# Sparse attention and routed experts on eight cores: instruction orders from a list scheduler, double-bank exponentials, and experts whose matrix products alternate

## The chip, the cores and the metric

The kernel runs on one Trainium2 chip with all 8 cores at work. Each core computes one of the eight batch elements, from its own copy of the inputs to its own slice of the output, and the cores exchange nothing. The metric is device time in microseconds (us) of the slowest core. The engines are named as the profile names them: PE (TensorE, the matrix products; PEld is its weight load), ACT (ScalarE), DVE (VectorE), POOL (GpSimd) and SP (SyncE, which here only issues transfers). Cores 0 to 3 form die 0, cores 4 to 7 die 1.

## The reference

One layer of a streaming encoder over 2048 frames plus 16 leading meta tokens, width 1024. What matters here is cut out:

```python
rel = relu(einsum('bqhd,bsd->bqhs', qi, ik))            # 8 small index heads, 32 wide
score = einsum('bqhs,bqh->bqs', rel, qw)                # one index score per key
score = where(admissible, score, -inf)
_, sel = top_k(score, 256)                              # the 256 best keys of each query
logits = einsum('bqhc,bqkc->bqhk', qa, c_sel) * SCALE   # 8 heads against shared latent keys
p = softmax(logits)                                     # over the chosen keys alone
o_lat = einsum('bqhk,bqkc->bqhc', p, c_sel)
o = einsum('bqhc,chd->bqhd', o_lat, w_uv)
...                                                     # gates, pooling branch, output projection
hg = silu(einsum(u, w_gate)) * einsum(u, w_up)          # 32 experts, two of them per token
y = y + einsum(hg * gate, w_down)
```

## The kernel before, in words

A core's work falls into six stages, one after the other: reading x, normalising and projecting it (0 to 130 us); the sparse attention (130 to 689); the gated merge of the two branches (689 to 860); output projection and routing (860 to 985); the experts (985 to 1250); the weighted sum of expert outputs and the last norm (1250 to 1344). The change touches the second and the fifth.

**Attention.** The queries are cut into 16 tiles of 128. Tile `p` of the plan is query block `ORDER[p]`, and it sees 16 + 128 (ORDER[p] + 1) keys; the order is 0, 2, ..., 14, 15, 13, ..., 1, so the tiles grow to 2064 keys at p = 8 and shrink again. For one tile:

- `score` items (L981 on): for a pair of index heads and a chunk of at most 512 keys, PE makes two products into two PSUM banks (L988), ACT takes the relu of each (L1088), PE adds both up in bank 7 with diagonal weights (L1000), and after four pairs ACT copies the chunk's scores out (L1095).
- the search (L1188 to L1204): instead of a sort, 16 rounds of bisection. In each, DVE counts the keys above a trial threshold (L1195), and POOL moves the threshold in two small operations (L946, L950). Then DVE writes a mask of 0 and -30000 (L1204). Two tiles are searched at a time, so that DVE counts one while POOL moves the other.
- `query`, `absorb`, `bound`, `shift`: the queries in latent space, their absolute values (DVE, L1153) and an upper bound of the logits (L1159 on).
- `mask` (L1036): the mask is turned by PE, four key blocks at a time, and copied out by DVE (L1182).
- `attend` steps, 304 in all, one for each key block and each half of the heads: PE writes 128 keys x 512 (four heads' queries) logits (L1047) and adds the mask to them (L1049); ACT takes the exponential (L1117) into one of four tiles; PE multiplies keys by exponentials into bank 4 (L1057, keys stationary) and a matrix of ones by exponentials into bank 5 (L1058), which gives the sums. After a half, ACT copies bank 4 (L1124), takes the logarithm of bank 5 (L1125) and exp(-x) of that (L1127), and POOL multiplies the two (L897).
- `convert`: in between, POOL issues 96 transfers that turn the expert weights from f32 into bf16 in DRAM (L905, L908).

What sets the order is `attend_plan`: one list, in which attend steps of tile p are blended in proportion with the score items of tile p + 4, the queries and masks of tile p + 1 and the searches of tiles p + 2 and p + 3. Every engine walks this one list and does its own part of each entry, in that order. PSUM banks 0, 1, 2, 3 and 6 are handed out in turn, whoever asks.

**Experts.** Rows of the tokens are gathered from DRAM by POOL's indirect transfers (L1667, three for each two experts), turned by PE (`pe_turn`, L1718) and copied out by ACT (L1786) and DVE (L1838). For expert x, PE does gate and up, 32 products of 192 columns (L1746); ACT takes silu (L1800), DVE the product (L1852). Then PE does the down products of expert x - 1: first for 128 rows, then for 64 rows (L1765), both through banks 6 and 7, which ACT (L1809) and DVE (L1862) empty; POOL scatters the rows back (L1675, L1682). SP loads the weights of expert x + 4 when gate and up of expert x are done. A conversion waits for the eighth before it (`CONV_DEEP`).

## Time and profile before

| | us |
|---|---|
| three runs, median | 1349.6 (1346.31 to 1356.95) |
| the profiled execution, whole | 1345.76 |
| its slowest core (core 1), first to last instruction | 1343.9 |
| of it: attention | 559 (130 to 689) |
| of it: gated merge, projection and routing | 171 and 125 |
| of it: experts | 265 (985 to 1250) |
| of it: last stage | 94 |

Busy time over the whole span, from the page: PE 1032.6 us (77%), DVE 775.2 (58%), ACT 741.0 (55%), POOL 525.0 (39%). These shares are means over stages that have different limits, so the sections below read each stage by itself. Matmuls are pipelined, and the busy time of PE counts each one's whole passage; the distance from the start of one to the start of the next is what a matmul costs in a full queue.

### The profile page before, as it was taken

What the parts mean: (1) busy time and instruction counts of PE and PEld (TensorE: products, weight loads), DVE (VectorE), ACT (ScalarE), POOL (GpSimd) and SP (SyncE); (2) the same over time, 40 slices, a digit from 0 to 9 for tenths busy, and PEclk for the clock granted to TensorE, in tenths of its full rate; (3) what the DMA queues carried; (4) which work ended last, traced back from release to release, by engine and by line L of the source; (5) the groups of instructions that cost most, each with busy time, mean ns of one, the idle gap of its engine ahead of it and who ended that gap; (6) DMA issues with size and microseconds to landing.
All of it is one profiled execution on the core that took longest, in us unless ns stands there. A gap on an engine that the chain in (4) does not pass through costs nothing.

```text
span 1343.9 us, 22825 instructions; the slowest of 8 cores (1316.3 to 1343.9 us)
## 1 busy us (share of the span) xinstructions
PE 1032.6 (77%) x6606; PEld 534.7 (40%) x6606; DVE 775.2 (58%) x1267; ACT 741.0 (55%) x1382; POOL 525.0 (39%) x924
## 2 busy tenths in 40 slices
PE   2886688899998999999879999897456877778100
PEld 2543233334333444444434444353343545555000
DVE  3656488999999886776414334356612322223595
ACT  5835478889888888888842222265122433333243
POOL 1047677665555555667620000022033233332122
PEclk9988679899999999999989999998678888989655
DMA  9503345577968798877983020263258789998795
GB/s 211 126 1 56 50 78 79 95 105 103 109 95 104 109 109 104 106 105 96 121 162 50 11 32 1 74 225 110 71 193 281 229 275 290 300 275 245 237 332 225
DMA packets 72143, 187.51 MB, mean 140 GB/s; under 512 B 16694, under 2 KB 28470, under 8 KB 65872
## 3 DMA queue, kind: packets, MB, share of 16 engines
q0 software_dynamic: 49136, 87.35, 39.7%
q1 hardware_dynamic: 18272, 86.05, 21.0%
q10 hardware_dynamic: 4608, 12.58, 2.3%
q8 instruction: 59, 0.97, 0.3%
q14 instruction: 68, 0.56, 0.2%
HBM read 222.93 MB, written 88.08 MB: 231 GB/s over the span
## 4 chain that ended last, share of the span: by engine, by line
PE 54%; ACT 11%; issue 10%; DVE 8%; DMA 5%; POOL 5%; another core or an unknown queue 3%; ACTq 1%; POOLq 0%; DVEq 0%; SPq 0%
PE ps L1268 8%; PE ps L1746 6%; PE ps L1765 5%; PE ps L1000 5%; PE ps L1057 4%; PE ps L1047 4%; DMA R<-y_rows 4%; PE ps L1049 3%; PE ps L1058 3%; PE ps L988 3%; PE ps L1620 3%; DVE R L1195 2%; PE ps L1257 2%; PE ps L1262 2%
## 5 line engine op out<-in xcount | busy, mean ns | idle before, releaser
L1195 DVE TENSOR_SCALAR_CACHE_REDUCE R<-R 128x272 bf16<-128x272 f32 (+14 forms) x240 | 336.7, 1422 | 68.5 <-POOL R L950 66.6
L1117 ACT ACTIVATE R<-ps,R 128x512 bf16<-128x512 f32 x304 | 209.9, 694 | 45.0 <-PE ps L1049 35.0
L1088 ACT ACTIVATE R<-ps 128x400 bf16<-128x400 f32 (+14 forms) x352 | 158.8, 516 | 34.8 <-PE ps L988 33.9
L946 POOL TENSOR_SCALAR R<-R 128x1 f32<-128x1 f32 x240 | 82.7, 344 | 136.1 <-DVE R L1195 133.4
L1057 PE MATMUL ps<-R 128*128 128x512 bf16 x304 | 117.1, 385 | 22.6 <-ACT R L1125 22.0
L1047 PE MATMUL ps<-R 128*128 128x512 bf16 x304 | 117.7, 387 | 2.5 <-DVE R L1159 2.0
L1049 PE MATMUL ps<-R 128*128 128x512 bf16 x304 | 117.3, 386 | 0.0
L1058 PE MATMUL ps<-R 128*128 128x512 bf16 x304 | 117.1, 385 | 0.0
L1268 PE MATMUL ps<-R 128*128 128x512 bf16 x512 | 116.0, 380 | 0.0
L1000 PE MATMUL ps<-R 128*128 128x400 bf16 (+14 forms) x352 | 104.0, 369 | 13.6 <-ACT R L1095 6.6
L1287 DVE TENSOR_TENSOR R<-R,ps 128x512 f32<-128x512 f32 x64 | 43.9, 688 | 117.9 <-ACT R L1277 85.3
L950 POOL TENSOR_SCALAR R<-R 128x1 f32<-128x1 f32 x225 | 89.1, 396 | 40.0 <-POOL R L946 39.7
L1746 PE MATMUL ps<-R 128*128 128x192 bf16 x1024 | 95.6, 255 | 8.5 <-issue 7.8
L1746 PEld LDWEIGHTS ps<-R 128*128 128x128 bf16 x1024 | 87.5, 101 | 23.7 <-issue 22.9
L1675 POOL DMA_INDIRECT y_rows<-R x32 | 31.8, 993 | 151.9 <-DVE R L1862 95.2
L1765 PE MATMUL ps<-R 128*128 128x512 bf16 (+1 forms) x256 | 82.6, 437 | 9.8 <-ACT R L1809 9.2
L1852 DVE TENSOR_TENSOR R<-R,ps 128x384 bf16<-128x384 f32 x32 | 17.7, 555 | 116.3 <-PE ps L1746 58.3
L988 PE MATMUL ps<-R 32*128 32x400 bf16 (+14 forms) x352 | 69.8, 365 | 14.8 <-DVE R L1182 7.9
L1718 PE MATMUL ps<-R 128*128 128x128 bf16 x384 | 33.0, 242 | 56.7 <-ACT R L1786 46.0
L1786 ACT COPY R<-ps 128x1024 bf16<-128x1024 bf16 x32 | 30.9, 1016 | 81.4 <-remote 46.6
L1268 PEld LDWEIGHTS ps<-R 128*128 128x128 bf16 x512 | 50.2, 98 | 60.9 <-issue 0.8
L1809 ACT COPY R<-ps 128x512 f32<-128x512 f32 x64 | 37.4, 584 | 63.2 <-PE ps L1765 63.2
(205 smaller groups left out, 1879.2 us busy)
## 6 DMA issues: line engine op xcount, KB each, us to landing
R<-expert_bf SPq DMA_DIRECT2D x32, 1024.0 KB
R<-x SPq DMA_DIRECT2D x32, 512.0 KB, 5.6
expert_bf<-w_eg POOLq DMA_DIRECT2D x32, 512.0 KB, 7.2
expert_bf<-w_eu POOLq DMA_DIRECT2D x32, 512.0 KB, 7.1
expert_bf<-w_ed POOLq DMA_DIRECT2D x32, 512.0 KB, 7.1
R<-expert_bf SPq DMA_DIRECT2D x32, 512.0 KB
R<-y_rows SPq DMA_DIRECT2D x16, 1024.0 KB, 28.3
out<-R ACTq DMA_DIRECT2D x16, 512.0 KB, 11.3
```

What stands on the lines that cost most here:

```text
L988: pe.matmul(banks[bk][:, 0:c1 - c0], lhsT=iqT_all[32 * a_:32 * a_ + 32, g_, 128 * j:128 * (j + 1)], rhs=ikT[32 * a_:32 * a_ + 32, c0:c1], ...
L1000: last = pe.matmul(banks[PSS][:, 0:c1 - c0], lhsT=diag2[p % 2][:, h, :], rhs=rbuf[RBUF_OF[key]][:, 0:c1 - c0], start=(h == 0), stop=(h == 7))
L1047: pe.matmul(banks[bk][:, 0:512], lhsT=cnT[:, kc0:kc0 + 128], rhs=qabs2[p % 2][:, 4 * q:4 * q + 4, :], start=True, stop=False)
L1049: pe.matmul(banks[bk][:, 0:512], lhsT=ident_bf, rhs=mrow, start=False, stop=True).then_inc(full.sem, 1)
L1057: pe.matmul(banks[ACC_O][:, 0:512], lhsT=ckeys[:, KEYS[p][ci], :], rhs=pT[g % 4], start=first, stop=last)
L1058: pe.matmul(banks[ACC_S][:, 0:512], lhsT=ones_bf, rhs=pT[g % 4], start=first, stop=last).then_inc(value.sem, 1)
L1088: act.activation(out=rbuf[RBUF_OF[key]][:, 0:c1 - c0], in_=banks[bank_of[key]][:, 0:c1 - c0], func=AF.Relu).then_inc(free_act.sem, 1)
L1117: act.activation(out=pT[g % 4], in_=banks[bank_of[s]][:, 0:512], func=AF.Exp, scale=ATTN_SCALE, bias=negsh[:, p % 2:p % 2 + 1]).then_inc(f ...
L1195: dve.tensor_scalar(out=junk2[p % 2][:, 0:S], in0=score3[p % 3][:, 0:S], scalar1=mids[:, n - 1:n], scalar2=None, op0=ALU.is_ge, op1=ALU.ad ...
L1268: last = pe.matmul(banks[set_ + 2 + i][:, 0:512], lhsT=wt[:, kc, n4 * 128:(n4 + 1) * 128], rhs=uT[:, kc, c0:c0 + 512], start=(kc == 0), st ...
L1746: last = pe.matmul(banks[2 + 2 * (x_ % 2) + i][:, CAP * fh:CAP * (fh + 1)], lhsT=wbuf[x_ % 4][:, c_:c_ + 128], rhs=xTm[x_ % 4][:, kc, :], ...
L1765: last = pe.matmul(banks[6 + hh][lo:hi, 0:512], lhsT=hd[:, f, t0:t1_], rhs=wt[:, c_:c_ + 512], start=(f == 0), stop=(f == 1))
```

## The change

In the attention:

- `attend_plan` is replaced by a class `Plan`. It holds queues of single operations, each with an engine, a duration, a latency and its predecessors, and picks at each turn the one that can start soonest by its own reckoning (index products, their relus and sums first among those within 300 ns). Each engine still walks one common list, but PE's part and ACT's part of a step now stand in it separately.
- PSUM is handed out in double banks: banks 0/1 and 2/3 (`WIDE`) to logits and index products, bank 6 to all the rest; 4/5 is the accumulator.
- ACT takes the relu of both heads of a pair in one instruction, and the exponential of two attend steps in one of 1024 columns. There are two exponential tiles of 1024 columns rather than four of 512, and two relu tiles rather than four.
- The value product has the exponentials stationary: four matmuls a step, one for each head, with 129 moving columns: 128 of the keys and a column of ones in `ckeys`. The sums come out as that column; `ones_bf` and bank 5's product are gone. Two matmuls of zeros (258 columns) open each accumulator.
- At the end of a half, ACT copies the accumulator once; DVE takes reciprocals of four columns; POOL scales; PE turns the four blocks (`turn`) and DVE copies them out (`turned`). Logarithm and exp(-x) are gone.
- The mask is not turned any more: a 128 x 128 block of it is the stationary operand of the mask product, and the identity moves. `mask` with its PE and DVE parts is gone.
- |q| is taken by ACT out of PSUM rather than by DVE out of SBUF.
- A conversion is due every 4800 ns of the plan's clock rather than 5600.

In the experts, `pe_experts` does gate of x, two of three turns, down of x - 1 for 128 rows, up of x, the third turn, down of x - 1 for 64 rows. DVE's copies of results stand in the same order.

```diff
-                    pe.matmul(banks[ACC_O][:, 0:512], lhsT=ckeys[:, KEYS[p][ci], :], rhs=pT[g % 4], start=first, stop=last)
-                    pe.matmul(banks[ACC_S][:, 0:512], lhsT=ones_bf, rhs=pT[g % 4], start=first,
-                              stop=last).then_inc(value.sem, 1)
+                    if first:
+                        for half in range(2):
+                            pe.matmul(acc[:, 512 * half:512 * half + 258], lhsT=ident_bf,
+                                      rhs=mk_ap(zero, 0, [[pstep(zero), 128], [0, 258]]), start=True, stop=False)
+                    for hh in range(4):
+                        c0 = 512 * (hh // 2) + 129 * (hh % 2)
+                        h0 = 512 * (g % 2) + 128 * hh
+                        done = pe.matmul(acc[:, c0:c0 + 129], lhsT=pT[g // 2 % 2][:, h0:h0 + 128],
+                                         rhs=ckeys[:, KEYS[p][ci], 0:129], start=False, stop=last and hh % 2 == 1)
+                    done.then_inc(value.sem, 1)
...
-                    act.activation(out=pT[g % 4], in_=banks[bank_of[s]][:, 0:512], func=AF.Exp, scale=ATTN_SCALE,
-                                   bias=negsh[:, p % 2:p % 2 + 1]).then_inc(free_act.sem, 1)
...
+                    act.activation(out=pT[n % 2], in_=pairs[plan.place[('logit', n)]][:, 0:1024], func=AF.Exp,
+                                   scale=ATTN_SCALE, bias=negsh[:, p % 2:p % 2 + 1]).then_inc(free_act.sem, 1)
...
+                        mask = mbm2[p % 2] if i == 16 else mb2[p % 2][:, kc0:kc0 + 128]
+                        pe.matmul(o, lhsT=cnT[:, kc0:kc0 + 128], rhs=qabs2[p % 2][:, 4 * q:4 * q + 4, :],
+                                  start=True, stop=False)
+                        last = pe.matmul(o, lhsT=mask, rhs=mk_ap(ident_bf, 0, [[pstep(ident_bf), 128], [0, 4], [1, 128]]),
+                                         start=False, stop=True)
...
-                    act.copy(out=ocp, in_=banks[ACC_O][:, 0:512]).then_inc(divide.sem, 1)
-                    act.activation(out=lnS, in_=banks[ACC_S][:, 0:512], func=AF.Ln).then_inc(divide.sem, 1)
...
-                    act.activation(out=rcpS, in_=lnS, func=AF.Exp, scale=-1.0).then_inc(divide.sem, 1)
+                    act.copy(out=orow, in_=v3(acc, 512)[:, :, 0:258]).then_inc(copied.sem, 1)
...
+                if x_ < N_EXP:
+                    pe_gate_up(pe, w, x_, 0)
+                if turn:
+                    pe_turn(pe, w, x_ // 2 + 1, 0, 2)
+                if x_ > 0:
+                    pe_down(pe, w, x_ - 1, 0)
+                if x_ < N_EXP:
+                    pe_gate_up(pe, w, x_, 1)
+                if turn:
+                    pe_turn(pe, w, x_ // 2 + 1, 2, 3)
+                if x_ > 0:
+                    pe_down(pe, w, x_ - 1, 1)
```

The scheduler's core, and some of its durations:

```diff
+            near = [r for r in ready if r[4] == soonest[4] and r[0] <= soonest[0] + self.SLACK]
+            t, _, kind, b, engine = min(near, key=lambda r: (r[2] not in self.FIRST, r[0], r[1]))
+            s = self.queues[kind].pop(0)
+            self.clock[engine] = t + self.needs(s)[1]
+            self.done[s] = self.clock[engine] + self.LATENCY[engine]
...
+            return 'PE', 226 + (220 if ci == 0 else 0), need, None
...
+            return 'PE', 866, need, self.WIDE
```

PE's order in the middle of the attention before (L1047 logits, L1049 mask, L1057 values, L1058 sums, L988 index products, L1000 their sum, L1019 absorb):

```order
L988 MATMUL ps<-R 128x432 x2
L1000 MATMUL ps<-R 128x432 x2
L1047 MATMUL ps<-R 128x512
L1049 MATMUL ps<-R 128x512
L1057 MATMUL ps<-R 128x512
L1058 MATMUL ps<-R 128x512
L1019 MATMUL ps<-R 128x128 x4
L1047 MATMUL ps<-R 128x512
L1049 MATMUL ps<-R 128x512
L1057 MATMUL ps<-R 128x512
L1058 MATMUL ps<-R 128x512
```

And now (L1076 logits, L1078 mask, L1095 values with sums, L1022 index products, L1037 their sum, L1056 absorb):

```order
L1078 MATMUL ps<-R 128x512
L1022 MATMUL ps<-R 128x400 x2
L1095 MATMUL ps<-R 128x129 x8
L1056 MATMUL ps<-R 128x128 x4
L1022 MATMUL ps<-R 128x400 x2
L1037 MATMUL ps<-R 128x400 x2
L1022 MATMUL ps<-R 128x400 x2
L1037 MATMUL ps<-R 128x400 x2
L1022 MATMUL ps<-R 128x400 x2
L1037 MATMUL ps<-R 128x400 x2
L1022 MATMUL ps<-R 128x384 x2
```

Four matmuls of 512 columns for a step have become two of 512 and four of 129; steps come in pairs, and index products, which stood one to two steps apart, now come in groups with no step between them.

PE's order in the experts before (L1746 gate and up, L1718 turns, L1765 down), for two experts:

```order
L1746 MATMUL ps<-R 128x192 x32
L1718 MATMUL ps<-R 128x128 x24
L1765 MATMUL ps<-R 128x512 x4
L1765 MATMUL ps<-R 64x512 x4
L1746 MATMUL ps<-R 128x192 x32
```

And now (L1781 gate or up, L1757 turns, L1798 down):

```order
L1781 MATMUL ps<-R 128x192 x16
L1757 MATMUL ps<-R 128x128 x16
L1798 MATMUL ps<-R 128x512 x4
L1781 MATMUL ps<-R 128x192 x16
L1757 MATMUL ps<-R 128x128 x8
L1798 MATMUL ps<-R 64x512 x4
L1781 MATMUL ps<-R 128x192 x16
```

The same matmuls stand there; up of expert x now stands behind two turns and half of the down products of expert x - 1, and between the two halves of the down products.

## Rows read from the trace of the kernel before

**Rows 1.** Spans and mean granted clock: core 1, and the median of each die.

```profile
core 1: 1343.9 us, clock 0.894
die 0 (median of its cores): 1341.0 us, clock 0.898
die 1 (median of its cores): 1321.5 us, clock 0.901
```

**Rows 2.** Windows of core 1 in the attention, columns in the first row.

```profile
core 1: us, PE busy (x) PEld busy (x) DVE busy (x) ACT busy (x) POOL busy (x), PEclk, DMA share, GB/s
130.00:250.00 120.00, 94.12 (x524) 38.16 (x524) 83.94 (x169) 84.39 (x182) 84.01 (x199) 0.77 0.48 75
250.00:450.00 200.00, 182.38 (x1063) 78.50 (x1064) 184.42 (x211) 170.62 (x334) 112.15 (x245) 0.96 0.74 102
450.00:620.00 170.00, 160.17 (x996) 76.71 (x994) 127.88 (x211) 147.11 (x272) 101.69 (x229) 1.00 0.83 105
620.00:689.00 69.00, 54.32 (x389) 29.07 (x387) 26.52 (x79) 53.47 (x91) 40.79 (x83) 0.98 0.88 116
```

**Rows 3.** Waits of core 1 from 130 to 689: total us, times, longest.

```profile
DVE R L1195 <- POOL R L950: 66.6, 64, 3.8
ACT R L1117 <- PE ps L1049: 35.0, 94, 1.9
```

**Rows 4.** Groups by line of core 1, 130 to 689: busy us, mean ns, idle before.

```profile
L1195 DVE TENSOR_SCALAR_CACHE_REDUCE R<-R 128x272 bf16<-128x272 f32 (+14 forms) x240 | 336.7, 1422 | 68.5 <-POOL R L950 66.6 <-POOL R L933 1.1
...
L1057 PEld LDWEIGHTS ps<-R 128*128 128x128 bf16 x304 | 30.1, 99 | 68.1 <-issue 38.6
...
L1153 DVE SCALAR_TENSOR_TENSOR R<-R 128x512 bf16<-128x512 bf16 x32 | 21.9, 690 | 20.3 <-ACT R L1109 20.1
...
L1182 DVE COPY R<-ps 128x512 bf16<-128x512 bf16 (+3 forms) x44 | 15.2, 347 | 3.7 <-PE ps L1036 3.6
```

**Rows 5.** Timeline of core 1, PE: start us, us, line, shape, count.

```profile
500.78 0.38 PE L1058 MATMUL ps<-R 128*128 128x512 bf16 x1
501.00 0.39 PE L1036 MATMUL ps<-R 128*128 128x128 bf16 x4
501.22 0.38 PE L1047 MATMUL ps<-R 128*128 128x512 bf16 x1
```

**Rows 6.** The same of ACT, where one instruction follows the other.

```profile
500.88 0.69 ACT L1117 ACTIVATE R<-ps,R 128x512 bf16<-128x512 f32 x1 [0.17 <-PE ps L1049]
501.47 0.58 ACT L1124 COPY R<-ps 128x512 f32<-128x512 f32 x1
501.94 0.61 ACT L1125 ACTIVATE R<-ps 128x512 f32<-128x512 f32 x1
502.64 0.63 ACT L1127 ACTIVATE R<-R 128x512 f32<-128x512 f32 x1
```

**Rows 7.** Windows of line L1057 alone, core 1: us, PE and PEld busy, clock.

```profile
450.00:620.00 170.00, 50.60 (x134) 13.09 (x134) 1.00 0.83 105
```

**Rows 8.** Windows of the experts, first core 1, then core 5, columns as in rows 2.

```profile
1002.00:1200.00 198.00, 143.33 (x1199) 98.81 (x1197) 53.84 (x100) 64.49 (x96) 70.75 (x70) 0.89 0.87 277
...
1002.00:1200.00 198.00, 160.51 (x1377) 110.87 (x1377) 63.13 (x114) 73.88 (x111) 80.27 (x79) 0.92 0.97 313
```

**Rows 9.** Timeline of core 1 in the experts, columns as in rows 5.

```profile
1108.17 2.81 PE L1746 MATMUL ps<-R 128*128 128x192 bf16 x32
...
1112.14 1.01 POOL L1667 DMA_INDIRECT R<-u_rows,R  x1 [0.27 <-issue]
...
1114.32 1.93 ACT L1786 COPY R<-ps 128x1024 bf16<-128x1024 bf16 x2 [4.01 <-remote]
1115.48 0.68 PE L1718 MATMUL ps<-R 128*128 128x128 bf16 x8 [3.51 <-ACT R L1786]
```

**Rows 10.** Waits of core 1 from 1002 to 1200: total us, times, longest.

```profile
ACT R L1786 <- remote: 42.6, 11, 4.3
```

**Rows 11.** Chain of waits of core 5: start us, us, what.

```profile
1094.63 20.12 DMA R<-u_rows,R
```

More of the change, by code:

```diff
@@ L1 @@
+import collections
 import math
@@ L153, in score_items @@
     return [(ch, c0, c1, pair) for ch, (c0, c1) in enumerate(chunks_of(ORDER[p])) for pair in range(4)]
-def select_steps(p):
-    if 16 + 128 * (ORDER[p] + 1) <= KTOP:
-        return [[('init', p)], [('short', p), ('fin', p)]]
-    rounds = [(p, n) for n in range(1, NIT + 1)]
-    return [[('init', p)] + rounds[:NIT // 2], rounds[NIT // 2:] + [('fin', p)]]
-def braid(old, new):
-    out, a, b = [], list(old), list(new)
-    while a or b:
-        both = [s.pop(0) for s in (a, b) if s]
-        trip = [u for u in both if not isinstance(u[0], str)]
-        out += [u for u in both if isinstance(u[0], str)]
-        if trip:
-            out += [('count', u[0], u[1]) for u in trip]
-            out.append(('narrow', trip))
-    return out
@@ L788, in read_ended @@
             w.wait_ge(s_pl, 2 * len(CHAINS))
-        PLAN_B = attend_plan()
-        ROT = [0, 1, 2, 3, 6]
+        plan = Plan().run()
+        PLAN_B = plan.order
         PSS = 7
-        ACC_O, ACC_S = 4, 5
+        acc = pairs[2][:, 0:1024]
         CONV_DEEP = 8
@@ L845, in build @@
+        for s in PLAN_B:
+            if s[0] in COUNTED:
+                COUNTED[s[0]].mark(s)
+            elif s[0] == 'start':
                 for i in range(3):
                     moved.mark(s + (i,))
[L847 to L856 removed]
@@ new lines, in pe_attend @@
+                    j = ORDER[p]
+                    ch, c0, c1, pair = score_items(p)[k]
+                    wide = pairs[claim(s)]
+                    for i in range(2):
+                        h = 2 * pair + i
+                        g_, a_ = h // 3, h % 3
+                        last = pe.matmul(wide[:, 512 * i:512 * i + c1 - c0],
+                                         lhsT=iqT_all[32 * a_:32 * a_ + 32, g_, 128 * j:128 * (j + 1)],
+                                         rhs=ikT[32 * a_:32 * a_ + 32, c0:c1], start=True, stop=True)
@@ new lines, in pe_attend @@
+                    last.then_inc(full.sem, 1)
+                elif s[0] == 'heads':
+                    p, k = s[1:]
+                    ch, c0, c1, pair = score_items(p)[k]
+                    w.wait_ge(diag.sem, diag.at[('diag', p, pair)])
+                    if pair == 0 and ch > 0:
+                        w.wait_ge(scored.sem, scored.at[('scored', p, ch - 1)])
+                    elif pair == 0 and p > 0:
+                        w.wait_ge(scored.sem, scored.at[('scored', p - 1, LAST_CHUNK[p - 1])])
+                    w.wait_ge(free_act.sem, free_act.at[('relu', p, k)])
+                    for i in range(2):
+                        h = 2 * pair + i
+                        last = pe.matmul(banks[PSS][:, 0:c1 - c0], lhsT=diag2[p % 2][:, h, :],
+                                         rhs=rbuf[ITEM_AT[(p, k)] % 2][:, i, 0:c1 - c0], start=(h == 0), stop=(h == 7))
+                    last.then_inc(heads.sem, 1)
```

722 lines of the change are left out of this document (361 added, 361 removed).

## The prediction

> **What bounds it now.** I read the cores first: die 0 is slower than die 1 by some 20 us at the same clock, and core 1 sets the time [rows 1]. Then the windows by stage, to see which engine fills each stretch of the attention [rows 2]; the waits, for what that engine waits for [rows 3]; the groups by line, for the terms that the change takes out [rows 4]; and the timelines, for what an instruction costs when its queue is full [rows 5, 6]. The attention has no single bound. From 130 to 250 no engine is over 80% busy and the clock is at 0.77: short tiles, where a search round is a chain DVE, POOL, DVE. From 250 to 450 DVE is at 92% and PE at 91% [rows 2]; the counts are 337 of the attention's 423 us of DVE, and DVE's idle time ends almost always on POOL's threshold step, 66.6 us in 64 waits [rows 3, 4]. From 450 to 620 PE is at 94% and DVE only at 75%: here PE sets the pace. In the last 69 us the tiles are short again, and PE and ACT are both under 80%.
>
> In the experts I compare two cores [rows 8]. Core 5 runs with a DMA share of 0.97, and its chain holds waits such as 20.12 us for gathered rows [rows 11]: its transfers are the bound. Core 1 has a share of 0.87 and moves 277 GB/s against 313. A stretch of its timeline shows why: gate and up are issued by 1110.98 (1108.17 + 2.81), with the turns close behind, yet ACT, which waits for a turn's signal, starts its copy only at 1114.32, about 1 us after POOL's third gather ends (1112.14 + 1.01), and the eight turns behind that copy wait 3.51 us [rows 9]. The waits have 11 of this kind in 198 us, nearly one in each pair of experts [rows 10]. Why PE's signals come late there the trace does not say; what PE could do in the meantime is what the change alters.
>
> **The terms, attention.** PE: 512 columns cost 0.22 us from start to start, four matmuls of 128 columns with a weight load each also 0.22 us together [rows 5]. A value step goes from two of the former (0.43) to four of the latter (0.22): -0.21 x 304 = -64 us. Turned masks go, 152 of 128 columns: -8. New are 32 turns of four, +7, and 64 matmuls of 258 columns at half a 512, +7. Sum -58, an eighth of the 491 us that rows 2 add up to. The mask product costs what it did: its operands only change places.
>
> ACT: an exponential of 512 takes 0.59 us start to start, a copy 0.47, the logarithm 0.70, and exp(-x) no less than a copy, say 0.54 [rows 6]. Exponentials of 1024 are not in the trace. At worst one costs two of 512, 1.18; at best 0.59 plus the 0.4 that the 512 further columns cost in a copy without its fixed part, 1.0. I take 1.05, near the lower end since it is one instruction with one fixed part: -0.13 x 152 = -20 us (0 to -27). Relus by two: 0 to -9, I take -5. Logarithm and exp(-x) go: 1.24 x 32 = -40. |q| comes: 0.47 x 32 = +15. Sum -50, of 456.
>
> DVE: |q| goes, -22; mask copies go, -15 and -3 for the meta blocks; 32 copies of turned outputs come, at about 0.4 +13; reciprocals and one more small mask each tile, at the 0.15 to 0.2 of its smallest instructions, +8. Sum -19, leaving 404. The 240 counts stay as they are. POOL keeps its work.
>
> **By stretch.** 130 to 250: a chain of rounds, nothing taken out of it; the new order may fill it better: 120 to 115. 250 to 450: DVE 184 less 8 is 176; with the two tiles' counts placed one by one rather than in braided blocks I expect 95% rather than 92%: 186, -14. 450 to 620: 134 value steps [rows 7], PE's work falls by 134 x 0.21 plus turned masks less turns, about 30, to 130; ACT is then first with 147 - 16 = 131, DVE has 121. Three engines nearly level are not filled as one is; at 92% it is 143: -27. Last 69: an eighth of PE, the end of a half shorter by ACT's 1.24 us: -9. Together -55. The check on it: DVE's 404 plus the 136 us that it idles now would give 540; I get 504, so I claim that 36 of the 136 idle us go, nearly all of them in the stretch where PE, now relieved, was what held DVE up.
>
> **The terms, experts.** The same matmuls. What goes is PE standing still: while the signals are late, up of expert x, the third turn and half of a down product can be issued, 1.4 + 0.7 + 0.9 us, against the 3.5 us that it stands now [rows 9]; the wait between the two halves of a down product, where ACT empties bank 6, goes as well. Then transfers are next: core 1 at 0.87 of the DMA time can gain up to core 5's 0.97, a tenth of the stage's 265 us, 27 us. Die 1, which has them full already, gains nothing; it is 20 us ahead, so that is also how far the slowest core can gain before die 1 is the slowest. I take -17, bounds 0 and -27. Merge, routing and last stage are left alone. Conversions come nearer to each other by a tenth; the DMA share is 0.83 to 0.88 late in the attention, and eight may be under way before POOL waits, so I cost them at nothing; without that slack POOL would stop, and the searches with it.
>
> **Sum.** The profiled execution took 1345.8 us, 3.8 below the median of the runs. 1345.8 - 55 - 17 = 1273.8; set to the median, **1277 us**.
>
> **A rule weighed.** Row: four pairs of weight load and 128 columns stand 0.055 us apart [rows 5]. The Trainium skill (TensorE: Matmul & The Clock Gate, Back-to-back issue gap) says that in a real kernel such a stream is spaced at about 81 ns, and 56 ns is the isolated gap. By that page 1216 value matmuls would cost 98 us rather than 67, an estimate, and the gain on PE would be 30 us less. By that rule, the trace does not agree: it has 56 where the page has 81.
>
> **The rivals.**
> - *Weight loads show.* All four loads of a step wait for the exponential that ACT has just written, and one load lasts 99 ns [rows 4]. If it is not hidden behind 129 columns, a step costs 4 x 0.099 = 0.40, and PE gains 9 rather than 64. Then 450 to 620 stays PE's, and only ACT's relief and the order count: attention -20, sum 1312. Against it: rows 5. Chance 0.06. The page's 81 ns would lie in between, attention -38, 1294; it is within the forecast's range.
> - *The clock.* With an eighth less to do PE stands still more often. The granted clock is 0.77 where PE is 78% busy and 0.96 to 1.00 where it is over 90% [rows 2]. If it falls to 0.88 in the middle 370 us, PE's 300 us there grow by some 12%, 36 us, half of it hidden behind DVE: attention -35, 1297. Chance 0.14. The Trainium skill (same page, The HAM clock gate) has the clock follow how busy the array has been; by that rule, the two stretches agree.
> - *Order by reckoning misses.* Queues are in order. Where a real duration leaves the plan's, an engine stands before an instruction that is not ready while others behind it are. Attention -30 and experts -8, 1311. Chance 0.12.
> - *Slower: two double banks.* Logits and index products shared five single banks; now they have two double ones. A pair of logits holds one for about 0.86 + 0.2 + 1.1 us, an index item for 0.5 + 0.9: 152 x 2.2 + 176 x 1.4 = 580 us. If the order lets on average only one be at work, as when a logit pair sits filled behind a group of relus, the attention takes 580 to 600 rather than 559, and with the experts' gain the whole comes to 1345.8 + 31 - 17, set to the median 1364. It decides from where fewer than 580/559, that is 1.04, of the two are in use on average. For the forecast 1.15 suffice, and the index products come in groups that use both in turn. Chance 0.05.
> - *Better than forecast.* DVE's 404 plus 60 for both ramps is 465: attention -90, experts -20, 1240. Chance 0.10 for 1255 or less.
>
> **How the numbers follow.** The forecast's own case has 0.53, with attention -40 to -70 and experts -8 to -25: 1255 to 1300. The range of 8 in 10 must reach to the clock's and most of the missed order's cases and leaves out the double banks and the far better end: 1248 to 1315. A measurement of this kernel can tell 1% from no change, 1336. Faster by over 1%: forecast, better, clock, weight loads and most of the missed order, 0.88. Within 1%: what is left of the missed order and the weight loads, 0.07. Slower: double banks, 0.05.
>
> **What would show it.** Value matmuls about 56 ns apart, or 99. Double exponentials at 1.0 to 1.18 us start to start. PE's busy time in the attention down by some 50, DVE's near 404 with idle time on POOL still the largest wait. The attention's length near 504. In the experts, a DMA share on die 0 of 0.95 and the wait before the third turn gone, the two dies' spans within 10 us. Wrong would be an attention over 530, PE waiting for ACT's relus at double banks, a clock under 0.9 in the middle, or an experts stage on core 1 as long as now.

## The result, and the profile after

The change takes **1340.6 us** (median of 20 runs, 1336.15 to 1353.88) where the kernel before, run beside it, takes 1350.4 (20 runs, 1344.56 to 1407.23). The ratio is 0.9942, with a 95% interval of 0.9915 to 0.9969: 0.6% faster, about 8 us, where 73 were forecast. The time lies outside the range, and in the band of 1% that the prediction had called no change and given 0.07. Some executions of every kernel fall into a slower state, with a lower granted clock on one die, and the ratios here and below are of the others alone.

The cores of the change, against [rows 1]:

```profile
core 6: 1337.6 us, clock 0.859
die 0 (median of its cores): 1329.1 us, clock 0.862
die 1 (median of its cores): 1329.6 us, clock 0.866
```

The dies are level now, and the granted clock has fallen from 0.894 on the slowest core to 0.859. Where the time went is told by the stages of that core (first and last instruction of each):

| us | before, core 1 | after, core 6 | forecast |
|---|---|---|---|
| attention | 558 | 574 | 504 |
| merge, projection, routing | 297 | 300 | as before |
| experts, from their first turn | 265 | 238 | 248 |
| last stage | 94 | 96 | as before |

All eight cores have 570 to 576 us of attention, against 554 to 559 before. So two things happened that nearly cancel: the experts became some 27 us shorter on the slowest core, more than forecast, and **the attention became 16 us longer where 55 were to go**.

Windows of the change in the attention, core 6, columns as in [rows 2] (us, then busy us and count of PE, PE's weight loads, DVE, ACT, POOL, then granted clock, DMA share, GB/s); the first is the whole:

```profile
130.00:706.00 576.00, 469.12 (x3616) 257.18 (x3616) 409.99 (x659) 390.75 (x517) 322.41 (x757) 0.86 0.83 96
130.00:250.00 120.00, 93.76 (x594) 44.54 (x594) 75.15 (x161) 72.56 (x108) 80.75 (x196) 0.71 0.81 92
250.00:450.00 200.00, 165.66 (x1188) 83.98 (x1186) 171.92 (x197) 146.04 (x189) 105.06 (x241) 0.89 0.92 107
450.00:620.00 170.00, 147.12 (x1267) 86.53 (x1267) 137.28 (x217) 125.13 (x161) 106.00 (x249) 0.93 0.94 106
620.00:706.00 86.00, 62.58 (x572) 42.14 (x570) 25.64 (x87) 47.02 (x62) 30.61 (x74) 0.83 0.43 57
```

Against [rows 2], every engine is less busy from 250 to 450 us: PE 166 of 200 us where it was 182, DVE 172 for 184, ACT 146 for 171. DVE and ACT did have their work cut, as forecast: 410 us and 391 us in all, from 423 and 456. PE had 58 us of 491 taken out, which leaves 433, and yet it is busy for 469. The other 36 us I put down to the clock: 0.71, 0.89, 0.93 and 0.83 in these four stretches, where [rows 2] have 0.77, 0.96, 1.00 and 0.98; below, three orders of the same matmuls bear this out. Besides, PE is idle for 107 us (576 - 469), where it was idle for 68. 433 + 36 + 107 is the attention's length; the forecast had 433 + 71.

Its groups by line, against [rows 4], and its waits from 130 to 706, against [rows 3] (us in all, times, longest):

```profile
L1232 DVE TENSOR_SCALAR_CACHE_REDUCE R<-R 128x400 bf16<-128x400 f32 (+13 forms) x240 | 335.5, 1425 | 66.9 <-POOL R L985 62.5 <-POOL R L970 3.5 <-POOL R L981 0.3
L1165 ACT ACTIVATE R<-ps,R 128x1024 bf16<-128x1024 f32 x152 | 166.9, 1114 | 46.2 <-PE ps L1078 32.0 <-PE ps L1095 13.2 <-PE ps L1022 0.5
L1095 PE MATMUL ps<-R 128*128 128x129 bf16 x1216 | 98.4, 228 | 8.8 <-ACT R L1165 7.0 <-ACT R L1142 1.4
```

```profile
DVE R L1232 <- POOL R L985: 62.5, 62, 2.6
DVE R L1220 <- PE ps L1103: 29.5, 21, 3.9
ACT R L1172 <- POOL R L933: 26.6, 7, 6.0
DVE R L1197 <- PE ps L1064: 20.0, 16, 2.2
PE ps L1022 <- ACT R L1126: 14.8, 33, 0.9
PE ps L1037 <- ACT R L1126: 14.4, 32, 0.9
PE ps L1046 <- ACT R L1156: 7.9, 6, 1.3
PE ps L1095 <- ACT R L1165: 7.0, 12, 0.8
```

The counts are what they were, and so is their wait for POOL (62.5 for 66.6 us). New is how DVE stands before the end of a half (L1220, the turned outputs), and before the bounds (L1197) it stands 20.0 us where it stood 9.9: its queue is in order, and the counts behind these entries wait with it. PE stands before relus (L1126) in both of its index steps, 29.2 us in 65 waits; before, that was 4.7 us in 10.

The chain of waits from 250 to 560 us, by line; the first is the change's (core 6), and under it some of its pieces (start us, us, what), the second is that of before (core 1), and the third that of the order called slack 100 below (core 4), whose attention takes 536 us:

```profile
by line: PE ps L1037 15.1%; ACT R L1126 12.8%; PE ps L1095 11.5%; issue 10.2%; PE ps L1076 9.9%; PE ps L1078 9.6%; PE ps L1022 8.4%; ACT R L1165 6.6%; PE ps L1046 4.5%; DVE R L1232 2.7%; PE ps L1090 1.2%; PE ps L1103 0.9%; POOL R L933 0.8%;
...
276.93 1.00 ACT R L1126
...
278.07 0.98 PE ps L1037 x2
279.05 0.53 PE ps L1022 x2
279.58 0.94 PE ps L1037 x2
280.51 0.54 PE ps L1022 x2
...
281.20 1.00 ACT R L1126
```

```profile
by line: PE ps L1000 13.0%; issue 11.9%; PE ps L1047 10.3%; PE ps L1057 10.1%; PE ps L1049 9.9%; PE ps L1058 9.5%; PE ps L988 7.7%; DVE R L1195 4.4%; ACT R L1117 4.1%; PE ps L1009 2.3%; ACT R L1124 2.1%; ACT R L1125 1.8%; ACT R L1088 1.8%; 
```

```profile
by line: ACT R L1126 12.9%; PE ps L1037 12.5%; PE ps L1095 11.8%; PE ps L1078 11.1%; issue 11.1%; PE ps L1076 8.7%; ACT R L1165 8.1%; PE ps L1022 7.4%; PE ps L1046 3.9%; DVE R L1232 1.8%; POOL R L981 1.7%; POOL R L985 1.4%; PE ps L1090 1.1%
```

Before, the chain is PE's queue, and ACT's lines named there have 9.8% together. After, relu and exponential alone have 19.4%: the chain goes from a filled double bank to ACT and back to PE. That belongs to the new way of working and not to the slow order, since slack 100 has 21.0% of it and is 38 us shorter.

### The profile page after: what moved, and what is told of

Read it like the earlier page. It is cut to its first block, busy times and chain, and to the rows that moved or that the text cites. A ratio compares the mean times of both kernels' runs of the same rounds, so it can differ in the third digit from the quotient of the medians.

```text
span 1337.6 us, 22935 instructions; the slowest of 8 cores (1319.3 to 1337.6 us)
## 1 busy us (share of the span) xinstructions
PE 1002.7 (75%) x7254; PEld 576.3 (43%) x7254; DVE 758.7 (57%) x1255; ACT 673.0 (50%) x1022; POOL 508.4 (38%) x925
## 4 chain that ended last, share of the span: by engine, by line
PE 51%; DMA 12%; ACT 11%; issue 11%; DVE 8%; POOL 5%; ACTq 0%; POOLq 0%; DVEq 0%; another core or an unknown queue 0%; SPq 0%
PE ps L1307 8%; DMA R<-u_rows,R 6%; PE ps L1037 5%; PE ps L1095 4%; PE ps L1781 4%; ACT R L1126 4%; DMA R<-y_rows 4%; PE ps L1076 3%; PE ps L1078 3%; PE ps L1022 3%; PE ps L1798 3%; PE ps L1046 2%; DMA R<-w_in 2%; PE ps L1659 2%; PE ps L1296 2%
## 5 line engine op out<-in xcount | busy, mean ns | idle before, releaser
L1232 DVE TENSOR_SCALAR_CACHE_REDUCE R<-R 128x400 bf16<-128x400 f32 (+13 forms) x240 | 335.5, 1425 | 66.9 <-POOL R L985 62.5
L1165 ACT ACTIVATE R<-ps,R 128x1024 bf16<-128x1024 f32 x152 | 166.9, 1114 | 46.2 <-PE ps L1078 32.0
L1126 ACT ACTIVATE R<-ps 128x800 bf16<-128x800 f32 (+14 forms) x176 | 142.5, 839 | 50.2 <-PE ps L1022 38.1
L1076 PE MATMUL ps<-R 128*128 128x512 bf16 x304 | 117.0, 385 | 4.7 <-ACT R L1165 4.0
L1895 DVE COPY R<-ps 128x512 f32<-128x512 f32 x64 | 44.2, 690 | 131.6 <-PE ps L1798 110.7
L981 POOL TENSOR_SCALAR R<-R 128x1 f32<-128x1 f32 x240 | 74.8, 312 | 113.1 <-DVE R L1232 110.0
L1037 PE MATMUL ps<-R 128*128 128x400 bf16 (+14 forms) x352 | 104.5, 396 | 16.7 <-ACT R L1126 14.4
L1078 PE MATMUL ps<-R 128*128 128x512 bf16 x304 | 116.8, 384 | 0.0
L1307 PE MATMUL ps<-R 128*128 128x512 bf16 x512 | 116.6, 381 | 0.0
L1781 PE MATMUL ps<-R 128*128 128x192 bf16 x1024 | 103.2, 258 | 8.5 <-issue 7.7
L1095 PE MATMUL ps<-R 128*128 128x129 bf16 x1216 | 98.4, 228 | 8.8 <-ACT R L1165 7.0
L1781 PEld LDWEIGHTS ps<-R 128*128 128x128 bf16 x1024 | 90.2, 103 | 31.1 <-issue 24.2
L985 POOL TENSOR_SCALAR R<-R 128x1 f32<-128x1 f32 x225 | 86.7, 385 | 40.3 <-POOL R L981 38.8
L1095 PEld LDWEIGHTS ps<-R 128*128 128x128 bf16 x1216 | 80.6, 102 | 31.8 <-issue 24.0
L1022 PE MATMUL ps<-R 32*128 32x400 bf16 (+14 forms) x352 | 68.8, 393 | 21.1 <-ACT R L1126 14.8
L1307 PEld LDWEIGHTS ps<-R 128*128 128x128 bf16 x512 | 50.4, 98 | 61.4 <-issue 1.7
L1798 PE MATMUL ps<-R 128*128 128x512 bf16 (+1 forms) x256 | 71.1, 402 | 6.2 <-ACT R L1860 6.1
L1757 PE MATMUL ps<-R 128*128 128x128 bf16 x384 | 35.4, 248 | 43.7 <-DMA R<-u_rows,R 38.5
## 6 DMA issues: line engine op xcount, KB each, us to landing
out<-R ACTq DMA_DIRECT2D x16, 512.0 KB, 10.6
```

The costliest lines, as they stand in the source:

```text
L985: pool.tensor_scalar(out=mids[:, n:n + 1], in0=dds[:, n - 1:n], scalar1=Wc[:, n:n + 1], scalar2=mids[:, n - 1:n], op0=ALU.subtract, op1=AL ...
L1022: last = pe.matmul(wide[:, 512 * i:512 * i + c1 - c0], lhsT=iqT_all[32 * a_:32 * a_ + 32, g_, 128 * j:128 * (j + 1)], rhs=ikT[32 * a_:32 * ...
L1037: last = pe.matmul(banks[PSS][:, 0:c1 - c0], lhsT=diag2[p % 2][:, h, :], rhs=rbuf[ITEM_AT[(p, k)] % 2][:, i, 0:c1 - c0], start=(h == 0), s ...
L1076: pe.matmul(o, lhsT=cnT[:, kc0:kc0 + 128], rhs=qabs2[p % 2][:, 4 * q:4 * q + 4, :], start=True, stop=False)
L1078: last = pe.matmul(o, lhsT=mask, rhs=mk_ap(ident_bf, 0, [[pstep(ident_bf), 128], [0, 4], [1, 128]]), start=False, stop=True)
L1095: done = pe.matmul(acc[:, c0:c0 + 129], lhsT=pT[g // 2 % 2][:, h0:h0 + 128], rhs=ckeys[:, KEYS[p][ci], 0:129], start=False, stop=last and ...
```

## The experiments

Each is timed beside runs of the kernel before; ratios are to those. Theory **O**: the order that the new planner finds sets the attention's length, with engines in order before work that is not ready, and the low clock follows from PE's idling. Rivals: the conversions' transfers, DVE's search chain, PE's own work, the hand-over between PE and ACT through two double banks.

**The two halves of the change apart.** `e1_experts_alone` is the kernel before with the new order of PE's work in the experts:

```diff
+                    pe_gate_up(pe, w, x_, 0)
+                if turn:
+                    pe_turn(pe, w, x_ // 2 + 1, 0, 2)
+                if x_ > 0:
+                    pe_down(pe, w, x_ - 1, 0)
...
```

> The kernel before with the change's order in the experts alone (PE and DVE). If the experts' part is worth what the two traces say (stage 265 to 229 us on core 1, 241 to 231 on core 4, the transfers then being the bound on every core), this kernel takes 1316 to 1326 us, ratio to before about 0.98, with the attention at 556 us. If the shorter stage came only because the cores reached it at other times, it is within 0.5% of before.

Measured: 1325.4 us, ratio 0.9817 (0.9726 to 0.9908). The experts take 228 to 236 us on every core, the attention 554 to 559. `e2_attention_alone` is the change with the experts' old order (the same diff, taken back):

> The changed kernel with the experts' part put back as before. The attention is then 573 us on every core, against 556 before, with the same wait for PE's late signals in the experts of die 0: 1359 to 1370 us, ratio 1.01 to 1.015. If both parts are independent, the ratios of this one and of the experts alone multiply to that of the change, 0.994.

Measured: 1366.9 us, ratio 1.0133 (1.0103 to 1.0162); attention 564 to 577. The product of the two ratios is 0.9948, the change's is 0.9942: as far as intervals of this width can tell, the halves do not touch each other. The attention's half alone makes the kernel 1.3% slower. PE's waits of core 1 from 1002 to 1200, first before, then e1:

```profile
PE ps L1718 <- ACT R L1786: 40.6, 12, 3.8
```

```profile
PE ps L1718 <- DMA R<-u_rows,R: 18.0, 11, 3.9
PE ps L1718 <- ACT R L1798: 7.2, 6, 1.7
```

The stall before the third turn has gone from 40.6 to 7.2 us, and what PE mostly waits for now is the transfer of the gathered rows, as the prediction had it.

**PE's work, more and less.** `e3_logits_twice` makes each logit product twice:

```diff
+                        pe.matmul(o, lhsT=cnT[:, kc0:kc0 + 128], rhs=qabs2[p % 2][:, 4 * q:4 * q + 4, :],
+                                  start=True, stop=True)
```

> The changed kernel with each of the 304 logit products issued twice; the second overwrites the first, so the result is the same and PE has 66 us more to do. Theory A (PE stands still too often, its clock falls to half for 160 to 180 us of the attention and that costs what the change had saved): the low clock shrinks to under 110 us and the time falls or at least holds, -15 to +5 us. Theory B (PE's queue order and waits are the bound, the clock only follows): PE's added work delays what stands behind it, and the time rises by 15 to 50 us.

Measured: ratio 1.0333 (1.0272 to 1.0393), attention 613 to 628: 40 to 53 us longer for 66 of work. `e7_no_mask_product` leaves that much out:

```diff
-                        last = pe.matmul(o, lhsT=mask, rhs=mk_ap(ident_bf, 0, [[pstep(ident_bf), 128], [0, 4], [1, 128]]),
-                                         start=False, stop=True)
...
```

> The changed kernel without the 304 mask products (L1078), so the output is not masked; order, waits and everything else stay. PE has 66 us less to do. Theory A (PE's work lies on the path through its in-order queue, as the 40 to 52 us that 66 us more cost show): 25 to 50 us less than the change. Theory B (with less to do PE's clock falls further and gives most of it back): less than 15 us gained and the time at low clock in the attention above 200 us.

Measured: 1321.2 us for the profiled execution, attention 549 to 558, some 20 us shorter for 66 us less; that lies between the two cases expected. Two windows of core 1:

```profile
250.00:450.00 200.00, 152.69 (x1154) 75.40 (x1151) 183.72 (x210) 156.25 (x203) 112.76 (x257) 0.93 1.00 112
450.00:620.00 170.00, 133.56 (x1260) 81.37 (x1260) 136.87 (x236) 130.07 (x170) 110.08 (x263) 0.92 1.02 114
```

With PE at 76% and 79%, no engine is near its limit but DVE in the first of the two. Work that is added to PE costs two thirds of itself; work that is taken away gives a third. PE's work alone does not explain the 574.

**The conversions.** The change also moves them from one each 5600 ns of the plan's clock to one each 4800, which I had costed at nothing.

```diff
-CONVERT_EVERY = 4800.0
+CONVERT_EVERY = 5600.0
```

> The changed kernel with a conversion due every 5600 ns of the plan's clock as before the change, instead of 4800. If the conversions, whose landing went from 7 to 12.6 us with the DMA share at 0.99 in places, hold up POOL or another engine, the attention shortens by 8 to 25 us. If they are under cover as predicted, it stays within 5 us, with landings back under 10 us.

Measured: 1317.5 us, ratio 0.9778 (0.9741 to 0.9816), attention 548 to 560. That looked like the transfers. But the interval also goes into the plan's reckoning, so the order of everything changes with it. Two kernels took the two apart by placing the conversions in a finished order:

```diff
+        PLAN_B, moved_ = [], 0
+        for s in plan.order:
+            if s[0] == 'convert':
+                continue
+            while moved_ < N_CONV and plan.began[s] >= 4800.0 * moved_:
+                PLAN_B.append(('convert', moved_))
+                moved_ += 1
+            PLAN_B.append(s)
+        PLAN_B += [('convert', i) for i in range(moved_, N_CONV)]
```

> The order that the scheduler finds with conversions every 5600, but the conversions themselves then issued at every 4800 of the plan's clock. Theory A (order alone): as fast as the kernel with 5600 throughout, 1315 to 1322. Theory B (transfers that come denser): as slow as the change, 1337 to 1344. Something between gives each its share.

> The mirror of the kernel with order 5600 and pace 4800: the change's own order, its conversions moved to every 5600 of the plan's clock. Theory A (order alone): 1336 to 1344, as the change. Theory B (density of transfers): 1315 to 1322.

Measured: 0.9832 (0.9746 to 0.9918) with the order of 5600 and the dense pace, attention 559 to 565; 0.9953 (0.9909 to 0.9997) with the order of 4800 and the slow pace, attention 571 to 576, the change's own. So the order counts for most of it. With the change's order the slow pace gains nothing; with the order of 5600 the dense pace costs some 6 of the 17 us that lie between e4 and the change, so that kernel falls between its two cases.

**The order alone.** Three kernels change the one number by which the planner prefers index work that would start a little later, and so the order, and not one instruction's kind or count (`e6` with conversions each 5400):

```diff
-    SLACK = 300.0
+    SLACK = 100.0
```

> The changed kernel with SLACK 100 instead of 300: index products, relus and sums are preferred only where they can start within 100 ns of the soonest operation. Conversions stay due every 4800. All durations and the work are the same, only the order differs. Theory A (the order that the scheduler happens to find sets the attention's length): 15 to 30 us less than the change, 1310 to 1326. Theory B (the denser conversions hold up the chip, and an order cannot help): within 6 us of the change.

> The changed kernel with SLACK 50 and conversions every 5400, work and durations unchanged. With the order as the cause, and PE's and DVE's waits at aux steps no longer than with SLACK 100, the attention takes 530 to 540 us and the kernel 1295 to 1305. If SLACK 100 was a lucky order and any other falls back, 1315 or more.

> The changed kernel with SLACK 800. The scheduler's own clock ends at 572 us with it, at 536 with 300 (the change), at 511 with 100. If the chip follows the order, the attention is over 600 us (573 with 300, 536 with 100) and the kernel 1368 to 1390. If other things than the order set the pace, it stays within 10 us of the change.

| slack | time, us | ratio (95%) | attention, us |
|---|---|---|---|
| 50, conversions each 5400 | 1299.0 | 0.9666 (0.9585 to 0.9747) | 533 to 536 |
| 100 | 1301.2 | 0.9644 (0.9559 to 0.9728) | 535 to 540 |
| 300, the change | 1340.6 | 0.9942 (0.9915 to 0.9969) | 570 to 576 |
| 800 | 1391.3 | 1.0305 (1.0264 to 1.0345) | 623 to 628 |

Windows of slack 100 (core 4), then of slack 800 (core 1):

```profile
130.00:670.00 540.00, 448.20 (x3571) 244.00 (x3612) 411.19 (x666) 390.61 (x519) 326.63 (x762) 0.90 0.86 102
130.00:250.00 120.00, 89.05 (x596) 42.52 (x600) 77.05 (x163) 74.14 (x112) 82.75 (x200) 0.75 0.69 90
250.00:450.00 200.00, 174.23 (x1333) 88.15 (x1346) 180.48 (x215) 159.62 (x205) 112.92 (x253) 0.92 0.95 108
450.00:620.00 170.00, 149.54 (x1322) 89.13 (x1341) 140.95 (x242) 128.57 (x169) 112.10 (x268) 0.97 0.99 114
```

```profile
130.00:760.00 630.00, 508.00 (x3616) 263.55 (x3617) 413.80 (x665) 395.75 (x518) 325.64 (x762) 0.79 0.72 88
250.00:450.00 200.00, 155.05 (x994) 72.52 (x994) 160.16 (x186) 128.80 (x163) 99.79 (x229) 0.81 0.89 108
450.00:620.00 170.00, 152.45 (x1118) 79.08 (x1117) 121.49 (x165) 114.44 (x144) 85.49 (x195) 0.79 0.81 100
```

The same 3616 matmuls (the trace of slack 100 lacks the records of 45) keep PE busy for 448 us at a granted clock of 0.90 (slack 100), for 469 at 0.86 (the change) and for 508 at 0.79 (slack 800). Slack 800 has 994 matmuls between 250 and 450 and is busy for 155 us; slack 100 has 1333 and is busy for 174. An order with more idle time loses twice, once in the idling and once in matmuls that run at the lower of the two clocks. With a DMA share of 0.95 to 0.99 the fast one also shows that transfers this dense leave room for a fast attention. All three of these kernels came out where the order as the cause has them, slack 100 beyond its 15 to 30 us. The Trainium skill (TensorE: Matmul & The Clock Gate, The HAM clock gate) has the clock follow how busy the array is; by that rule, the traces agree: 0.92 and 0.97 where PE does 1333 and 1322 matmuls, 0.81 and 0.79 where it does 994 and 1118.

**What the cut of the value step is worth.** `e10_value_512` has the order of slack 100 and puts two products of 512 columns, as before the change, in the place of the four of 129 and the zeros:

```diff
+                    for half in range(2):
+                        done = pe.matmul(acc[:, 512 * half:512 * half + 512], lhsT=ones_bf,
+                                         rhs=pT[g // 2 % 2][:, 512 * (g % 2):512 * (g % 2) + 512], start=first, stop=last)
```

> The order of SLACK 100 unchanged, but each value step done by two matmuls of 512 columns with a stationary tile of ones, as long as the two of before; the two matmuls of zeros are left out. The attention's output is then not the values but ones (that part of the computation is left out). PE has 57 us more to do than with SLACK 100. Theory A (the value product's saving does reach the end): the attention grows by 30 to 50 us over 536. Theory B (the clock takes the saving back, since two long matmuls keep PE busy): it grows by less than 15 us, and the time at low clock falls from 112 to 129 us to under 80.

Its whole time, 2479 us, says nothing: its attention writes other numbers, and the last stage, 1434 us instead of 94, shows that the rest took another way through the program. The attention is read alone: 570 to 573 us on all cores, 35 more than the 536 of slack 100, for 57 us more of PE's work (64 less the zeros). So the new value step does what it was to do, at six tenths of the forecast's price for a microsecond of PE. The same run says what the rest of the change is worth: PE's work is here 433 + 57 = 490 us, that of the kernel before, and the attention takes 570 to 573 us where that one takes 554 to 559. Even with the better order the planner's list and the double banks, taken together, are some 15 us worse than the old list; only the shorter value step makes up for it.

**DVE, then ACT, made short in the change's own order.** `e12_half_counts` counts half of the scores:

```diff
-                dve.tensor_scalar(out=junk2[p % 2][:, 0:S], in0=score3[p % 3][:, 0:S], scalar1=mids[:, n - 1:n],
+                dve.tensor_scalar(out=junk2[p % 2][:, 0:S // 2], in0=score3[p % 3][:, 0:S // 2], scalar1=mids[:, n - 1:n],
```

> The change, its orders instruction for instruction, with one edit: each of the 240 counts (L1232) reads only the first half of its scores. The other half of every count is left out, so thresholds and chosen keys are others and the time of the experts may be another too; what is read is the attention's length. The counts are 335 us of the 410 that DVE is busy in the attention; half of their columns is some 150 us of DVE less, and every round of a search is some 0.65 us shorter. Theory (PE works through its queue at a low clock, and the other engines stand before work that is not ready because the order has it too early): the counts are only one of four queues that hold each other up, and most of what they free stays idle: attention 573 to between 530 and 560, DVE busy about 260, the clock no higher than now. Rival (the chain of search rounds, DVE then POOL then DVE, is what sets the attention's end, and the order is slow because it places the rounds badly): nearly all of what a round loses is gained where two tiles are not counted at a time, and more: attention 470 or less. Nothing in between 470 and 530 would tell them apart by itself; there the ratio of us gained to us of DVE removed (0.1 to 0.3 by the theory, over 0.6 by the rival) is what is compared with the two thirds and the third that PE's work gave.

Measured: attention 564 to 571. Its window (core 0), and the wait of its counts:

```profile
130.00:704.00 574.00, 467.28 (x3573) 257.79 (x3618) 274.05 (x664) 390.56 (x516) 322.54 (x762) 0.86 0.84 96
```

```profile
DVE R L1232 <- POOL R L985: 94.5, 107, 3.1
```

136 us of DVE's work gone (410 to 274), 4 us gained, less than even the theory had expected (attention 530 to 560). DVE, whose idle time I had read as the thing to fill, bounds next to nothing in this order. (The whole time of the profiled execution was 1333 us; no ratio with an interval came of this run.) `e13_half_relu_exp` does the same, from the fourth tile on, to ACT's two double-bank operations:

```diff
+                    cols = c1 - c0 if p < 3 else (c1 - c0) // 2
...
+                    cols = 1024 if p < 3 else 512
+                    act.activation(out=pT[n % 2][:, 0:cols], in_=pairs[plan.place[('logit', n)]][:, 0:cols], func=AF.Exp,
```

> The change, its orders instruction for instruction, with one edit: from the fourth tile on, each relu (L1126) and each exponential (L1165) works on half of its columns; the other half is left out and PE uses what an earlier one left there. Read is the attention's length alone. It takes some 60 us of relus and 70 to 75 us of exponentials from ACT, about 130 of its 391, as many as e12 took from DVE, and it shortens each time that a double bank is held by 0.4 to 0.5 us. If the hand-over between PE and ACT over two double banks sets the pace: attention 573 to 525 or less, a gain of more than a third of what was taken, PE's waits for relus (L1022 and L1037, 29 us) and ACT's for logits nearly gone, and the clock up. If the order itself does, whatever the durations: 555 to 570, as in e12.

Measured: 1300.3 us, ratio 0.9672 (0.9545 to 0.9798), attention 532 to 540. Window and waits of core 0:

```profile
130.00:670.00 540.00, 446.68 (x3604) 253.58 (x3605) 408.07 (x660) 283.19 (x516) 324.29 (x758) 0.88 0.90 102
250.00:450.00 200.00, 171.27 (x1334) 91.35 (x1332) 190.17 (x218) 112.16 (x209) 118.08 (x268) 0.95 1.00 111
```

```profile
PE ps L1022 <- ACT R L1127: 5.9, 14, 0.5
PE ps L1037 <- ACT R L1127: 4.7, 14, 0.9
```

38 us gained for 108 us of ACT (391 to 283): just over a third, at 535 between the two limits that I had set, but for each microsecond taken out some ten times what DVE's cut gave. PE's waits for relus fall from 29.2 to 10.6 us, PE's busy time from 469 to 447 with the clock up. `e14_half_act_dve` has both edits:

> The edits of e12 and of e13 together: half of each count, and from the fourth tile on half of each relu and exponential, are left out; orders as in the change. DVE is then busy about 274 us, ACT 260, POOL 322, and PE alone keeps its work, 433 us at full clock. If PE and ACT hold each other, and DVE only joins once they don't: attention 490 to 520, well under e13. If PE's own queue with its low clock and its waits for late work of the search (POOL's two steps a round are left as they are) is what remains: within 15 us of e13. Under 480 would say that the order costs nothing of its own and that the durations decide.

Measured: 1292.8 us, ratio 0.9616 (0.9449 to 0.9782), attention 525 to 537. DVE relieved as well gives 5 us more. In what is left, about 530, PE is busy for 449 us; the longest of its waits are those before the ends of halves and before bounds, and no run takes these apart.

## Why the prediction was wrong, step by step

- **The terms of work were near.** 512 columns and four of 129 cost what [rows 5] said. Timelines of the change (core 6), PE and then ACT:

```profile
401.31 0.61 PE L1095 MATMUL ps<-R 128*128 128x129 bf16 x8
401.76 0.38 PE L1076 MATMUL ps<-R 128*128 128x512 bf16 x1
401.98 0.38 PE L1078 MATMUL ps<-R 128*128 128x512 bf16 x1
```

```profile
401.43 1.11 ACT L1165 ACTIVATE R<-ps,R 128x1024 bf16<-128x1024 f32 x1 [0.26 <-PE ps L1078]
402.44 0.59 ACT L1156 ACTIVATE R<-ps 128x512 bf16<-128x512 f32 x1
```

  Eight value matmuls in 0.45 us are 56 ns each, so the weight loads do not show. The Trainium skill (TensorE: Matmul & The Clock Gate, Back-to-back issue gap) has about 81 ns for such a stream in a real kernel; the trace does not agree. The double exponential takes 1.01 us from start to start, at the good end of 1.0 to 1.18. ACT lost 65 us rather than 50. DVE came to 410, forecast 404.
- **"By stretch" failed.** It gave the new order fills of 95% in the second stretch and 92% in the third, for which it named no row, only the hope that a planner that counts each operation's time would fill the engines as well as the old order or better. The change fills DVE to 86% and PE to 87% there. Even slack 100, with 50 the best order of these work terms, reached 536 with DVE idle for 125 us; I had claimed 36 of the 136 idle us, and 11 went. In the change DVE's idle time grew by 30.
- **The planner's own clock does not enter the forecast.** It ends at 536 us for the change, 511 for slack 100 and 572 for slack 800 (stated with e11 before that was built), and the cores take 574, 536 and 625: it puts the orders in the right order and is 25 to 53 us short. So of the 70 us between the forecast's 504 and the 574, 32 could be read from the plan before anything ran, and 38 are what the chip adds to it: the low clock, which the plan's durations leave out, and the waits where real durations leave the plan's, the rival at 0.12 ("Order by reckoning misses"). The runs do not split the 38 between the two; the rival had 25 us for its part.
- **"PE's relief comes out as time" failed with it.** The removed 58 us were taken at nearly their full worth. Measured, a microsecond of PE is worth about 0.6 in a good order (e10), and in the change's 0.3 when taken away (e7) and 0.7 when added (e3).
- **The clock, a rival at 0.14, came in.** It said that PE would lose 36 us, and PE's busy time is 36 over what the terms leave, but the agreement is luck: the rival had them all in the middle at a clock of 0.88, and the middle has 0.89 and 0.93 while the two ends fell as well, to 0.71 and 0.83. It also had half of them hidden, and a full gain from the order beside them. Low clock and bad order are not two cases of which one comes, as my chances had it: the one makes the other.
- **The double banks, the rival at 0.05, came near.** Its 1364 had the attention at 590, and it took 574; its sign, PE waiting for relus, is in the waits. To divide its 580 us by 574 would only say the length in other words, so I paired each fill in the traces with the ACT instruction that drains it. A pair of logits holds a double bank for 3.7 us on average and an index item for 1.8, where I had priced 2.2 and 1.4. That is 882 us of holding (core 6), and in 334 of them the bank stands filled and ACT has not begun on it. The 548 that are left are near the 580, and over the 564 us from the first fill to the last drain they are one double bank at work, while on average 0.6 of another stands filled: what the rival had described. In slack 100 (core 4) banks are held for 811 us, 266 of them filled; in slack 800 (core 1) for 947, 382 of them filled. What differs is mostly the logits: a filled pair stands for 1.2, 1.6 and 1.9 us in slack 100, 300 and 800. But PE's waits for relus do not tell a slow order from a fast one, for slack 100 has as much of them, 29.2 us:

```profile
PE ps L1037 <- ACT R L1126: 19.3, 42, 1.0
PE ps L1022 <- ACT R L1126: 9.9, 22, 0.9
```

- **"Conversions cost nothing"** was nearly right of the transfers (0 us in e9, 6 in e8) and wrong of the edit: by way of the order those 800 ns cost 17 us (e4 against the change).
- **The experts** went as argued, with the size missed: -27 to -28 on the slowest core for -17, at or past my bound of -27. The two ends of the 27 rested on a die 1 that gains nothing; it did gain, from 237 to 244 us down to 229 to 233 on the die without late signals, at a DMA share of 0.99 from 1070 to 1200 us. The dies are level to within 10 us, as said.

What stays open: how much of the 38 us that ACT's halves gave is the bank that is held, and how much ACT's place in the chain whatever the banks; and whether the longer standing of filled logits makes an order slow or only comes with it. A third double bank would tell; all eight banks are in use, so it wasn't tried. Nor do the runs show which choice of the planner at slack 300 is the bad one; they show that its orders span 92 us with the same instructions.

The kernel to keep is the change with slack 100, or 50 with conversions each 5400: 1301 and 1299 us, some 3.5% faster than before, and not to be told apart.

## What to carry to other kernels

When an edit replaces the order of the work, its cost terms give only how much each engine has to do; how much of a bound engine's relief becomes time has to be measured, by adding and removing work in that order, and here it was 0.3 to 0.7. If the scheduler keeps a clock of its own, read where it ends before forecasting: here it ranked the orders rightly, and every order took longer on the chip than on that clock. Treat a scheduler's tie-breaking number as a thing to sweep before anything else is judged, since any edit of a duration or an interval draws a new order. And idle time does not tell which engine holds the others up: in the change ACT idles for 185 us and DVE for 166, and the cut in ACT's work gave 38 us while halving DVE's largest line gave 4. The chain of waits, with PE and ACT in it, pointed the right way.

## What the hardware showed that I had not expected

PE's signals that come late in the experts, which ACT and DVE see as waits that no engine of the core ends, are in each profile on one die alone, and not always on die 0. In the profiles of before, of e1 and of most others they are on die 0; in the change's and in that of e12, on die 1. It goes with the chip and not with the kernel: on the chip of e12 the kernel before, in the run of 1350.3 us, has its cores 0 to 3 at 1313 to 1323 us and its cores 4 to 7 at 1330 to 1349. The change, core 5, from 1002 to 1200:

```profile
DVE R L1895 <- remote: 19.7, 5, 4.8
ACT R L1837 <- remote: 14.4, 8, 2.7
```

Its cores 0 to 3 have no such wait, while core 1 of the kernel before had 42.6 us of them at one of ACT's lines alone [rows 10]. So the slow die of the kernel before was slow for this and not for its number, and a comparison of core with core across two profiles would have given the experts' edit 36 us (265 to 229 on core 1) instead of the 26 between late die and late die. The cause of the late signals is not shown; only that the one looked at comes with POOL's gathers [rows 9] and that the new order hides most of their cost.
